# LRU chain and convolutions placed one stage forward on VectorE and ACT; sample rows and decay polynomial on PSUM operands

**Profiler page.** How to read it: one execution, slowest core, us unless ns; L and a number is a source line. 1 busy time by engine, 2 the same in 40 slices (tenths; PEclk the granted TensorE clock), 3 DMA queues, 4 the chain that set the end, 5 groups by cost and what they waited for, 6 DMA issues and landing times.

```text
span 1195.6 us, 20737 instructions
## 1 busy us (share of the span) xinstructions
PE 1134.1 (95%) x8502; PEld 1043.1 (87%) x8502; DVE 469.5 (39%) x618; ACT 372.5 (31%) x497; POOL 467.0 (39%) x265
## 2 busy tenths in 40 slices
PE   5899989999999999899899889999999999999995
PEld 5899989999999988765454579999999999999994
DVE  5586583123421230557662624352332233200115
ACT  5113433322211225255545313342322222212211
POOL 5333455555443423215511133444434344344440
PEclk9899999999999999999999989999999999999997
DMA  5532117324622223442116573223232322222201
GB/s 172 167 104 73 53 53 227 104 75 123 195 74 83 90 75 113 160 134 52 33 42 221 162 264 106 84 94 101 76 105 71 104 95 80 96 71 98 97 26 72
DMA packets 109362, 126.28 MB, mean 106 GB/s; under 512 B 10670, under 2 KB 102982, under 8 KB 107775
## 3 DMA queue, kind: packets, MB, share of 16 engines
q1 hardware_dynamic: 105784, 120.19, 32.2%
q10 hardware_dynamic: 3527, 5.39, 1.4%
HBM read 111.38 MB, written 16.17 MB: 107 GB/s over the span
## 4 chain that ended last, share of the span: by engine, by line
PE 75%; issue 13%; POOL 5%; DVE 3%; DMA 2%; ACT 1%; SPq 0%; ACTq 0%; POOLq 0%; DVEq 0%
PE D L1770 55%; PE E L1770 6%; PE D L2021 5%; POOL w_lo L729 4%; PE D L2006 1%; PE D L2007 1%; DMA w_raw<-in_w_in 1%; DVE nmax L1484 1%; PE E L1987 1%; PE E L2077 1%; PE E L1956 1%; DMA slot<-in_cache_win 1%; PE E L1982 0%; PE E L2037 0%; DVE yT L1123 0%
## 5 line engine op out<-in xcount | busy, mean ns | idle before, releaser
L729 POOL TENSOR_TENSOR w_lo<-w_raw,w_hi 128x1024 fp32r<-128x1024 f32 x164 | 402.0, 2473 | 565.4 <-ACT w_hi L821 544.5
L821 ACT ACTIVATE w_hi<-w_raw 128x1024 fp32r<-128x1024 f32 x164 | 164.1, 1049 | 300.1 <-PE D L1770 243.6
L1770 PE MATMUL D<-hH,w_hi 128*128 128x260 f32 x1152 | 239.9, 290 | 7.6 <-POOL w_lo L729 5.5
L1770 PE MATMUL D<-hH,w_lo 128*128 128x260 f32 x1152 | 233.5, 285 | 0.0
L1770 PE MATMUL D<-hL,w_hi 128*128 128x260 f32 x1152 | 233.5, 285 | 0.0
L1770 PEld LDWEIGHTS D<-hH,w_hi 128*128 128x128 f32 x1152 | 179.9, 191 | 12.5 <-POOL w_lo L729 5.7
L1770 PEld LDWEIGHTS D<-hL,w_hi 128*128 128x128 f32 x1152 | 179.4, 190 | 0.0
L1770 PEld LDWEIGHTS D<-hH,w_lo 128*128 128x128 f32 x1152 | 179.3, 190 | 0.0
L1770 PE MATMUL D<-onH,w_lo 128*128 128x260 f32 x816 | 164.5, 283 | 0.0
L1770 PE MATMUL D<-onH,w_hi 128*128 128x260 f32 x816 | 164.3, 282 | 0.0
L1770 PE MATMUL D<-onL,w_hi 128*128 128x260 f32 x816 | 164.2, 283 | 0.0
(11 more groups left out here) (357 smaller groups left out, 1490.8 us busy)
## 6 DMA issues: line engine op xcount, KB each, us to landing
w_raw<-in_w_in SPq DMA_DIRECT2D x64, 512.0 KB, 5.0
w_raw<-in_w_ffn_in SPq DMA_DIRECT2D x44, 512.0 KB, 4.1
slot<-in_cache_kv SPq DMA_DIRECT2D x64, 128.0 KB, 2.6
w_raw<-in_w_ffn_out SPq DMA_DIRECT2D x16, 512.0 KB, 4.0
rows_b<-rnorm_d SPq DMA_DIRECT2D x8, 512.0 KB, 4.7
w_raw<-in_w_nsa_out SPq DMA_DIRECT2D x8, 512.0 KB, 9.0
slot<-in_cache_win SPq DMA_DIRECT2D x16, 256.0 KB, 4.6
w_raw<-in_w_o SPq DMA_DIRECT2D x8, 512.0 KB, 4.2
```

The lines of the kernel that those rows point to most:

```text
L729: nc.gpsimd.tensor_tensor(wl[b][:, x], raw[b][:, x], wh[b][:, x].bitcast(F32), ALU.subtract)\
L821: nc.scalar.activation(wh[b][:, x], raw[b][:, x], ACT.Copy).then_inc(hi_done, 1)
L1770: ins = mm(out2[:, a, 0:HALF], lhsT, rhs[:, a * HALF:(a + 1) * HALF], start=first, stop=last)
```

**Old kernel.**

| what | us or share |
|---|---|
| median of 3 runs | 1195.12 (1194.12 to 1198.5) |
| time of the profiled execution | 1197.33 |
| its span | 1195.6 |
| TensorE busy | 1134.1 (95%) |
| VectorE busy | 469.5 (39%) |
| ACT busy | 372.5 (31%) |
| GpSimd busy | 467.0 (39%) |
| chain that ended last | TensorE 75%, issue 13%, GpSimd 5%, VectorE 3%, DMA 2%, ACT 1% |

**Task.**

```python
def _layer_mixers(h, pos, lp, nsa_fn, sc_prev, lru_conv_prev, lru_h0):
    (q, kv_c, kv_s, kv_w, g_nsa, b_sc, c_sc, x_sc, x_lru, y_lru, g_mix) = jnp.split(
        h @ lp['w_in'], SPLIT_POINTS, axis=-1)
    ...
    conv_u, sc_state = _causal_conv(c_sc * x_sc, sc_prev, lp['w_sc_conv'])
    u_sc = (b_sc * conv_u) @ lp['w_sc_out']
    xc, lru_conv_state = _causal_conv(x_lru, lru_conv_prev, lp['w_lru_conv'])
    xc = xc + lp['b_lru_conv']
    gates = jax.nn.sigmoid(...)                     # two 8-block products of xc, plus bias
    log_a = -LRU_C * gates[0] * jax.nn.softplus(-lp['lru_lambda'].astype(jnp.float32))
    a = jnp.where(reset, 0.0, jnp.exp(log_a))
    mult = jnp.where(reset, 1.0, jnp.sqrt(-jnp.expm1(2.0 * log_a)))
    bx = mult * gates[1] * xc.astype(jnp.float32)
    h_last, hs = lax.scan(_lru_step, ...)           # h = a * h + bx over the tokens
    u_lru = (hs * jax.nn.gelu(y_lru)) @ lp['w_lru_out']
    gm = jax.nn.sigmoid(g_mix.reshape(B, T, 3, D_MODEL))
    out = (gm[:, :, 0] * u_nsa + gm[:, :, 1] * u_sc + gm[:, :, 2] * u_lru) @ lp['w_o']
    return out, ...

x = x + mixers(_rmsnorm(x, g1));  x = x + (silu(h @ w_gate) * (h @ w_up)) @ w_out
```

**Patch.** The scaled sample rows (`xs_sc`) stay in PSUM, in `xs_turn`, and the values of the decay polynomial are held in a piece of PSUM (`sp_tmp`), so that its instructions have at least one PSUM operand. The C_C weights are loaded ahead of the store of xT. ACT makes the high part of chunk 2 before it waits for `hb_ready`, and that of chunk 3 behind its exponential. On VectorE the LRU convolution is no longer interleaved with the C_C copies one for one: two of the four C_XL copies come later, between the convolutions. The LRU chain starts ahead of the C_B tiles and is interleaved with them. ACT's order follows; its two mixing tanh now run ahead of the weight splits, and the window cache copy is issued earlier.

```diff
@@ tiles
-        xs_sc = over("xs_sc", [P, KT, NS])
+        xs_turn = D[1][:, 1, 32:32 + KT * NS].rearrange("p (k s) -> p k s", s=NS)
+        sp_tmp = E[:, 3, 256:256 + 11 * WT].rearrange("p (a t) -> p a t", t=WT)
@@ sync
+            load_pair(C_C, COL_C)
             sp.wait_ge(x_evac, QT + 1)
             sp.wait_ge(x_evac_a, KT - QT)
             sp.dma_start(xT_d, xT[:, :, :]).then_inc(x_kept, 16)
-            for c, col in ((C_C, COL_C), (C_X, COL_X), (C_B, COL_B), (C_YL, COL_YL)):
+            for c, col in ((C_X, COL_X), (C_B, COL_B), (C_YL, COL_YL)):
                 load_pair(c, col)
@@ scalar
-                    nc.scalar.activation(hH[:, :, SEQ:T], xs_sc[:, :, :], ACT.Copy).then_inc(norm_hi, 1)
+                    nc.scalar.activation(hH[:, :, SEQ:T], xs_turn, ACT.Copy).then_inc(norm_hi, 1)
...
+            hi(1, 0)
             act.wait_ge(hb_ready, 2)
-            nc.scalar.activation(spl[:, 2, :], spl[:, 1, :], ACT.Exp).then_inc(lam_exp, 1)
-            for k in (1, 2, 3):
+            nc.scalar.activation(sp_tmp[:, 2, :], sp_tmp[:, 1, :], ACT.Exp).then_inc(lam_exp, 1)
+            hi(1, 1)
+            for k in (2, 3):
                 for b in range(2):
                     hi(k, b)
...
+            act.wait_ge(neg_la, WT)
+            nc.scalar.activation(la[:, :, :], t0[:, :, :], ACT.Exp, scale=-1.0).then_inc(la_exp, 1)
+            nc.scalar.activation(lm[:, :, :], t0[:, :, :], ACT.Tanh).then_inc(la_exp, 1)
+            act.dma_start(win_s[0, :, 0:PAST - 1].rearrange("s t c g d -> t s (c g d)"),
+                          cache_win[0, :, 1:PAST].rearrange("s t c g d -> t s (c g d)")).then_inc(rows_moved, 16)
             for ft in range(WT):
                 act.wait_ge(tile_free[ft % 2], 1 + C_B + ft // 2 + 1)
                 nc.scalar.activation(vH[:, ft, :], th[:, ft % 2, :], ACT.Copy).then_inc(v_hi, 1)
-                if ft % 2 == 1:
-                    hi(4, ft // 2)
-            act.wait_ge(neg_la, WT)
-            nc.scalar.activation(la[:, :, :], t0[:, :, :], ACT.Exp, scale=-1.0).then_inc(la_exp, 1)
-            nc.scalar.activation(lm[:, :, :], t0[:, :, :], ACT.Tanh).then_inc(la_exp, 1)
+                if ft == 1:
+                    hi(4, 0)
+                    act.wait_ge(mult_sq, 1)
+                    nc.scalar.activation(lm[:, :, :], lm[:, :, :], ACT.Sqrt).then_inc(mult_ready, 1)
+            hi(4, 1)
             hi(5, 0)
-            act.wait_ge(mult_sq, 1)
-            nc.scalar.activation(lm[:, :, :], lm[:, :, :], ACT.Sqrt).then_inc(mult_ready, 1)
             hi(5, 1)
...
             act.wait_ge(h_ready, WT + 2)
+            act.wait_ge(tile_free[1], 1 + C_MIX1)
             nc.scalar.activation(la[:, :, :], cb[:, :, :], ACT.Square).then_inc(y_sq, 1)
-            mix(0, C_MIX1)
+            mix_tanh(0, C_MIX1, 0)
             act.wait_ge(gelu_arg, 2)
             nc.scalar.activation(la[:, :, :], la[:, :, :], ACT.Tanh, scale=GELU_C).then_inc(gelu_tanh, 1)
+            mix_tanh(0, C_MIX1, 1)
+            hi(C_MIX1 // 2 + 1, 0)
             act.wait_ge(lr_prod, 1)
             nc.scalar.activation(lrH[:, :, :], lm[:, :, :], ACT.Copy).then_inc(v_hi, 1)
...
+            hi(C_MIX1 // 2 + 1, 1)
@@ vector
-            nc.vector.tensor_tensor(xs_sc[:, :, :], xs_sc[:, :, :], spread_s.unsqueeze(1).to_broadcast(full), ALU.mult)\
+            step(nc.vector.tensor_copy(rstd[:, SEQ:T], spread_s))
+            settle()
+            nc.vector.tensor_tensor(xs_turn, xs_turn, rstd[:, SEQ:T].unsqueeze(1).to_broadcast(full), ALU.mult)\
                 .then_inc(xs_scaled, 1)
...
-                    nc.vector.tensor_tensor(hL[:, :, SEQ:T], xs_sc[:, :, :], hH[:, :, SEQ:T].bitcast(F32),
+                    nc.vector.tensor_tensor(hL[:, :, SEQ:T], xs_turn, hH[:, :, SEQ:T].bitcast(F32),
                                             ALU.subtract).then_inc(norm_lo, 1)
...
+            own_tile(0)
+            own_tile(1)
             dve.wait_ge(tables_turned, 3)
...
             for q in (13, 11, 9, 7, 5, 3):
                 settle()
-                step(nc.vector.scalar_tensor_tensor(spl[:, 8, :], spl[:, 8, :], 1.0 / q, spl[:, 7, :],
+                step(nc.vector.scalar_tensor_tensor(spl[:, 8, :], spl[:, 8, :], 1.0 / q, sp_tmp[:, 7, :],
                                                     ALU.add, ALU.mult))
...
+            own_conv(0)
+            own_tile(2)
+            own_conv(1)
+            own_tile(3)
+            own_conv(2)
+            c_tile(0)
+            own_conv(3)
+            for n in range(1, WT):
+                c_tile(n)
...
+            dve.wait_ge(gate_tanh, WT)
+            for ft in range(WT):
+                nc.vector.tensor_scalar(t0[:, ft, :], t0[:, ft, :], 1.0, sp4[:, ft:ft + 1], ALU.add, ALU.mult)\
+                    .then_inc(neg_la, 1)
...
+            b_tile(0)
             dve.wait_ge(la_exp, 2)
             step(nc.vector.tensor_tensor(t0[:, :, :], la[:, :, :], la[:, :, :], ALU.mult))
+            v_low(0)
             settle()
             nc.vector.scalar_tensor_tensor(lm[:, :, :], t0[:, :, :], 1.0, lm[:, :, :], ALU.add, ALU.mult)\
                 .then_inc(mult_sq, 1)
+            b_tile(1)
             dve.wait_ge(gate_tanh, 2 * WT)
             step(nc.vector.scalar_tensor_tensor(t1[:, :, :], t1[:, :, :], 1.0, xc[:, :, :], ALU.add, ALU.mult))
+            v_low(1)
+            b_tile(2)
             dve.wait_ge(mult_ready, 1)
...
+            v_low(2)
+            settle()
             step(nc.vector.scalar_tensor_tensor(t1[:, :, :], lm[:, :, :], 0.5, t1[:, :, :], ALU.mult, ALU.mult))
             dve.wait_ge(mult_sq, 1)
+            settle()
+            b_tile(3)
+            scan(0)
+            v_low(3)
+            scan(1)
+            scan(2)
+            y_tile(0)
+            scan(3)
...
+            for n in range(1, WT):
+                y_tile(n)
```

More of the change, by code:

```diff
@@ L891, in _, with mix_tanh @@
+            hi(4, 1)
             hi(5, 0)
-            act.wait_ge(mult_sq, 1)
-            nc.scalar.activation(lm[:, :, :], lm[:, :, :], ACT.Sqrt).then_inc(mult_ready, 1)
             hi(5, 1)
+            def mix_tanh(i, c0, m):
+                act.wait_ge(pe_done, 4 * i + 2 * c0 + m + 1)
+                nc.scalar.activation(pair(th[:, m, :]), D[m][:, :, 0:HALF], ACT.Tanh, scale=0.5)\
+                    .then_inc(tile_free[m], 1)
             def mix(i, c0):
                 for m in range(2):
[L898 to L903, removed]
+                    mix_tanh(i, c0, m)
+                for b in range(2):
+                    hi(i + c0 // 2 + 1, b)
@@ L912, in _ @@
             nc.scalar.activation(lrH[:, :, :], lm[:, :, :], ACT.Copy).then_inc(v_hi, 1)
-            act.dma_start(win_s[0, :, 0:PAST - 1].rearrange("s t c g d -> t s (c g d)"),
-                          cache_win[0, :, 1:PAST].rearrange("s t c g d -> t s (c g d)")).then_inc(rows_moved, 16)
+            hi(C_MIX1 // 2 + 1, 1)
             with act.Fori(1, 4) as i:
@@ L1139, in x_tile @@
                 nc.vector.tensor_copy(xT[:, ft, 0:SEQ], E[:, ft, :]).then_inc(x_evac, 1)
-            xs_turn = D[1][:, 1, 32:32 + KT * NS].rearrange("p (k s) -> p k s", s=NS)
             dve.wait_ge(tables_turned, 2)
@@ L1147, in _ @@
             dve.wait_ge(tables_evac, 1)
-            nc.vector.tensor_tensor(xs_sc[:, :, :], xs_turn, g_cols[:, 0, :].unsqueeze(2).to_broadcast(full), ALU.mult)\
+            nc.vector.tensor_tensor(xs_turn, xs_turn, g_cols[:, 0, :].unsqueeze(2).to_broadcast(full), ALU.mult)\
                 .then_inc(xs_scaled, 1)
@@ L1191, in _, with own_tile @@
                     dve.wait_ge(xs_scaled, 2)
-                    nc.vector.tensor_tensor(hL[:, :, SEQ:T], xs_sc[:, :, :], hH[:, :, SEQ:T].bitcast(F32),
+                    nc.vector.tensor_tensor(hL[:, :, SEQ:T], xs_turn, hH[:, :, SEQ:T].bitcast(F32),
                                             ALU.subtract).then_inc(norm_lo, 1)
             dve.wait_ge(consts_ready, 2)
-            for n in range(WT):
+            def own_tile(n):
                 c, m = C_XL + n // 2, n % 2
                 nc.vector.tensor_copy(pair(exl[:, n, 3:3 + T]), tile(c, m)).then_inc(tile_free[m], 1)
+            own_tile(0)
+            own_tile(1)
             dve.wait_ge(tables_turned, 3)
@@ L1206, in _ @@
             lam = vecT[:, :, V_LAM:V_LAM + 1].squeeze(2)
-            step(nc.vector.tensor_scalar(spl[:, 0, :], lam, -1.0, None, ALU.mult))
+            step(nc.vector.tensor_scalar(sp_tmp[:, 0, :], lam, -1.0, None, ALU.mult))
             settle()
-            step(nc.vector.tensor_scalar(spl[:, 3, :], spl[:, 0, :], 0.0, 4.0, ALU.max, ALU.mult))
-            nc.vector.tensor_tensor(spl[:, 1, :], spl[:, 0, :], lam, ALU.min).then_inc(hb_ready, 1)
+            step(nc.vector.tensor_scalar(spl[:, 3, :], sp_tmp[:, 0, :], 0.0, 4.0, ALU.max, ALU.mult))
@@ L1213, in _ @@
+            nc.vector.tensor_tensor(sp_tmp[:, 1, :], sp_tmp[:, 0, :], lam, ALU.min).then_inc(hb_ready, 1)
             dve.wait_ge(lam_exp, 1)
```

(57 more changed lines are left out.)

**After the run.** Change in run time: -1.1%.

The changed kernel takes 1182.95 us (median of 4 runs, 1182.54 to 1184.23) where the kernel before takes 1195.19 us (1194.12 to 1198.5): a ratio of 0.989, 95% interval 0.987 to 0.991, or 12.2 us less. The profiled execution took 1184.23 us, its span is 1182.5 us. TensorE is busy for 96% of it, with 1129.5 us against 1134.1 us; VectorE went from 469.5 us busy to 441.1 us with two instructions more.

The account below looks back on a forecast made before the run. TensorE, busy for 95% of the span, was taken to bound the kernel. Gains of 5.5 + 2.4 + 1.5 + 4 = 13.4 us less 3 us of new waits gave about 10.5 us net: 1184.5 us, between 1179 and 1190.5.

Parts of the forecast that it names:

- what takes the wait before chunk 2 away: Early stage: ACT's split ahead of its wait and earlier weights remove all 5.5 us, plus 2.4 us of half clock behind it.
- Early stage, size: Before chunk 2 and behind it: 5.5 us of wait and 2.4 us from TensorE's half clock, 7.9 us forecast.
- counter-case: Early polynomial still takes 9.74 us, TensorE held some 6 us; near 1199 us; chance 0.03 for slower by over 0.5%.
- Sample rows: Low part of the sample rows: PSUM operands and the added copy save about 1.5 us of TensorE's 4.7 us wait.
- LRU chain: LRU stage: chain moved forward wins 4 us of 5.9 us of waits, tanh 3.8 us and C_YL 2.1 us.
- New waits: C_B tiles and first C_YL tile: VectorE's wide steps cause two or three waits of 1 to 2 us, 3 us in all.
- The forecast's way to a slower kernel: Polynomial of 9.74 us ahead of third C_XL copy, LRU chain holding C_B tiles 8 us or more; near 1199 us.

**Why the prediction was nearly right, and which step was not.**

The prediction was 1184.5 us, between 1179 and 1190.5; 1182.95 us were measured. Forecast were 10.5 us less, 12.2 us came.

**The main cause.** TensorE lost two sets of waits. In the early stage it stood 5.5 us before chunk 2 and then ran at 1.2 GHz for 4.9 us; its tiles now come 6.3 us earlier relative to chunk 0 (first C_X tile at 77.10 instead of 83.86 us). In the LRU stage the waits for ACT's tanh and for a C_YL copy are gone. With the chain alone moved forward, the tiles came 4.5 us earlier net, and the kernel took 0.9952 of the time before (0.9926 to 0.9979). The early stage as a whole was not run alone; it is the 6.4 us by which the changed kernel's tiles lie ahead of those of the kernel with only the chain moved, from the first C_X tile to the last row maxima of the prompt attention. Together the two are 11 of the 12 us.

**The step that failed: what takes the wait before chunk 2 away.** The prediction gave all of 5.5 + 2.4 us to ACT's split ahead of its wait and to the earlier load. With these alone on the kernel before, the first C_X tile came only 1.9 us earlier: the wait turned into two of 1.8 us for C_C copies, which stood behind the decay polynomial and the convolution on VectorE. With VectorE's order alone (decay vector and polynomial ahead of the last two C_XL copies) it came 3.4 us earlier. With ACT's order and the load put back in the changed kernel the wait of 5.5 us stayed away, and the tile was still 2.6 us earlier than before. With SBUF operands put back in the changed kernel it was 2.3 us later. So each order takes the named wait away and meets a next one, and the 6.3 us were reached only with both orders and the PSUM operands together. The changed kernel with VectorE's early order alone put back was not run: whether the PSUM operands and ACT's order would do without it stays open.

**Early stage, size.** 7.9 us were forecast and 6.3 us came. Most of the rest went to a new wait of 1.4 us for the last C_XL copy, where two convolution steps on VectorE took 5.04 us beside GpSimd. The prediction had no wait at this place but in its counter-case.

**Sample rows.** Forecast were 1.5 us from PSUM operands. The low part went from 2.22 to 0.21 us and TensorE's wait for it from 4.7 to 2.9 us, but at the end of chunk 0 only 0.5 us were left, and even these are not shown to come from the operands. With SBUF operands the same step took 0.39 us in the kernel with only the chain moved, where TensorE waited 2.8 us for it, and 0.76 us in the changed kernel with SBUF operands put back. And in the changed kernel with ACT's order and the load put back it took 0.21 us from PSUM, and TensorE still waited 3.8 us. By the starts of GpSimd's pieces and their some 2.3 us each, the step on SBUF ended with such a piece each time, so its length tells when it met one. The term of 1.5 us was read from one such meeting.

**LRU chain.** Forecast were 4 us of the 5.9 us of waits for the tanh and the C_YL copy. All of them went, and with them the clock drop behind the C_YL wait. In the kernel before that stretch has a granted clock of 0.66:

```profile
152.00:157.00 5.00, 4.85 (x27) 4.86 (x28) 4.95 (x6) 1.45 (x1) 1.73 (x1) 0.66 0.38 100
```

3.9 us came up to the last C_YL copy and 1.7 us up to chunk 11. The other two tanh waits (1.6 and 0.7 us) came later, and about 0.8 us in small steps over the mixing chunks, with no wait of TensorE listed. Here the prediction was too careful; it left the clock out.

**New waits.** Forecast were 3 us, at the C_B tiles and the first C_YL tile. There were none there. The prediction priced VectorE's wide steps by the 4.40 us of before, and that one took 2.32 us in its new place, where GpSimd was busy for only 0.07 of 15 us. The cost came elsewhere: chunk 13's split stood behind the LRU product on ACT, 2.8 us of wait and a clock of 0.74 behind it. With that one line moved ahead, chunk 13's tile came 4.35 us earlier and the kernel took 0.9865 of the time before (0.9838 to 0.9892). So the term had the wrong place, at VectorE's copies and not in ACT's order, and what did come was larger than its 3 us.

**The sum.** For the early stage and the sample rows 9.4 us were forecast and 6.8 us came; for the chain less its new waits 1 us was forecast and 5.1 us came (5.6 - 2.4 + 1.9). That the total is near is in part luck, as the misses had opposite signs.

**The forecast's way to a slower kernel** needed a polynomial of 9.74 us ahead of the third C_XL copy. It took 1.12 us from PSUM, and in SBUF at the new place 1.15 us, behind one step held for 2.25 us. The place alone takes most of the 9.74 us away, and the PSUM operands are worth 2.3 us at the first C_X tile in the changed kernel.

**What stays open.** 1.3 us of the traces' 13.1 us arise in the sample attention, which was not changed. From the last row maxima of the prompt attention to the first tile behind the sample attention it took 92.6 us in the kernel before and 91.3 us in the changed one, and 88.6 us with only the early split and 88.7 us with only the chain moved. The granted clocks there were 0.92, 0.94, 0.96 and 0.98. These differences are as large as what single edits won, so gains are read here from the moments ahead of that stage. They fit a difference between executions, but that was not tested.

**What to carry to other kernels.**

A wait at the head of the list is worth its length only as far as the next engine in line is ready: before counting it, shift the tiles behind it forward and see which copy or split they meet; here 7.9 us of wait and slow clock were worth 1.9 us while VectorE stayed as it was. When an engine executes in written order, look for short, widely awaited work (a weight split of 2 us) behind a long wait, and put it ahead; chunk 13's split, moved by one line, was worth 4.35 us at its chunk. Price a VectorE step on SBUF by whether GpSimd runs beside it in its new place, not by its duration in the old one: the same wide step took 4.40 and 2.32 us.

**What the runs showed of the hardware.**

In these traces VectorE steps with SBUF operands alone were often held while GpSimd worked, to the end of a GpSimd piece and whatever their own size. The six steps on 4 elements took 161 ns at the least and 2294 ns in the median before, beside four GpSimd pieces of some 2.3 us each. With one PSUM operand they took 157 ns each, the first three of them while GpSimd was still at work (until 40.3 us). A 64-column subtraction took 2.22, 0.76 or 0.39 us from SBUF, by how much of a GpSimd piece was left, and 0.21 us with a PSUM operand. The Trainium skill, SBUF — State Buffer, section "SBUF: two separate sides", calls the pair of ports that the two engines share an exclusive lock held for the whole instruction; a VectorE operation takes it in a 2-port perf mode, or with two SBUF inputs against a GpSimd operation that reads SBUF. The trace agrees on the whole instruction: of the six steps, which have two SBUF inputs, those that were held took 2.3 us, as long as a GpSimd piece, and a step with one SBUF input was held until 40.6 us, where GpSimd's piece ended. Which mode that step ran in, the trace does not show. GpSimd was slowed too: two of its pieces took 8.44 us beside wide VectorE steps and 4.75 us elsewhere in the same kernel.

Idle times of like length did not cost the same. Behind 2.13 us of idle at 152 us the clock was 0.66 for 5 us in the kernel before, and behind 1.83 us at 68.5 us it was 0.70 in the kernel with the early split alone; behind 2.13 us at 56.0 us in the kernel with SBUF operands it stayed at 1.00:

```profile
56.00:62.00 6.00, 6.00 (x50) 6.00 (x51) 5.82 (x14) 0.00 (x0) 0.00 (x0) 1.00 0.39 118
```

The same 2.8 us of wait for a C_XL or low part was followed by 0.50 over 4.9 us in one kernel and by 0.74 over 5.6 us in another. So in these traces a short wait cost TensorE between its own length and about twice that, an estimate from these rows, and it takes the row to know.
